# Expert blocks in pairs on two sets of weight buffers, after ten rotated blocks

### What does this kernel compute?

```python
def hier_moe(xf, w_rg, b_rg, w_re, b_re, w1, w3, w2):
    ...
    expert = g_idx * EXPERTS_PER_GROUP + top_i      # two experts of each token
    ...
    counts = jnp.bincount(e_flat, length=N_EXPERTS)
    padded = (counts + MOE_BLOCK - 1) // MOE_BLOCK * MOE_BLOCK
    ...
    def expert_block(args):
        xblk, e = args
        return (jax.nn.silu(xblk @ w1[e]) * (xblk @ w3[e])) @ w2[e]

    yb = lax.map(expert_block, (xb, block_exp)).reshape(R, D)
    out = jnp.zeros((T + 1, D), yb.dtype).at[row_tok].add(yb * row_gate[:, None].astype(yb.dtype))
    return out[:T]
```

### What was edited?

The blocks stand in ascending order of experts, and the guess is experts 0 and 1. Ten blocks rotate through the three sets instead of twelve. After them a loop takes two blocks at a time, the even one on the set `wside` and the odd one on `wslot`, and one indirect DMA gathers the 128 rows of the next pair. The last one or two blocks run in a short loop on `wside` alone, with a gather of 64 rows each. No load in the loops is skipped when the expert repeats. The semaphores of the loads count pieces in three groups (first halves of w1 and w3, second halves, w2) instead of six single pieces. The diff, cut:

```diff
@@ -271,7 +271,7 @@
         third_at = m0 + 3 * D + 256 + 12 * TT
         wthird = [ar_u[:, c * 2048:(c + 1) * 2048] for c in (0, 2, 1)] + [part(third_at + c * 2048, [2048]) for c in range(3)]
         wsets = [wslot, wside, wthird]
-        rotated = 12
+        rotated = 10
 
...
@@ -349,22 +349,24 @@
                           ("gathered", "xt_full", "xt_ready", "gate_full",
                            "up_full", "sg_ready", "h_ready", "htp_full", "ht_ready", "y_ready", "y_written",
                            "w2_done")} for l in range(2)]
-        mload = [[sem(f"mload{c}_{l}") for c in range(6)] for l in range(2)]
-        sload, tload = [sem(f"sload{c}") for c in range(6)], [sem(f"tload{c}") for c in range(6)]
+        mload = [[sem(f"mload{g}_{l}") for g in range(3)] for l in range(2)]
+        sload = [[sem(f"sload{g}_{l}") for g in range(3)] for l in range(2)]
+        tload = [sem(f"tload{g}") for g in range(3)]
         mdone = [[sem(f"mdone{c}_{l}") for c in range(2)] for l in range(2)]
-        stored, piece_free = sem("stored"), sem("piece_free")
+        stored = sem("stored")
 
         block = ctx.enter_context(nc.Block())
         TILES_OF = [TT, LT]
 
-        def loads(l, b, c):
-
-            uses = rotated // 3
+        GROUP = (0, 1, 0, 1, 2, 2)
+
+        def loads(l, b, g):
+
             if b % 3 == 0:
-                return mload[l][c], 16 * (b // 3 + 2)
+                return mload[l][g], 32 * (b // 3 + 2)
             if b % 3 == 1:
-                return sload[c], 16 * ((uses + 1) * l + b // 3 + 2)
-            return tload[c], 16 * (uses * l + b // 3 + 1)
+                return sload[l][g], 32 * (b // 3 + 2)
+            return tload[g], 32 * ((rotated // 3) * l + b // 3 + 1)
         ROUTED = "onehot", "nblk", "cmp"
         ROUTE_SUMS = "logits", "counts", "ranks", "starts", "exp_row", "tab_full"
...
@@ -523,51 +525,47 @@
                 def load(c, e, n=0, wanted=None):
                     dst = wsets[n][c].rearrange("p (k f) -> p k f", k=4 if c < 4 else 2)
                     src = (w1, w3, w2)[c // 2][bass.ds(e + l * NE, 1), c % 2].rearrange("e p k f -> (e p) k f")
-                    sp.dma_start(dst, src, cond=wanted).then_inc((mload[l], sload, tload)[n][c], 16)
-
-                def block_of(b, done, n=0, repeats=False):
+                    sp.dma_start(dst, src, cond=wanted).then_inc((mload[l], sload[l], tload)[n][GROUP[c]], 16)
+
+                def block_of(b, done, n=0):
                     e = sp.value_load(exp_i[0:1, bass.ds(b, 1)], min_val=0, max_val=NE - 1)
-                    wanted = None
-                    if repeats:
-                        wanted = sp.snap(e != sp.value_load(exp_i[0:1, bass.ds(b - 1, 1)], min_val=0, max_val=NE - 1))
                     for c in ORDER:
                         sp.wait_ge([mdone[l][0], q["gate_full"], mdone[l][1], q["up_full"], q["w2_done"], q["w2_done"]][c], done)
-                        if repeats:
-                            sp.sem_inc(piece_free, 1)
-                        load(c, e, n, wanted)
+                        load(c, e, n)
 
                 if l == 0:
                     sp.wait_ge(xc_ready, 2 * KT + 4)
...
-                        load(c, NE - 1)
+                        load(c, 0)
                     sp.wait_ge(o_evac, 2 * (UNITS // 4))
                     for c in (4, 5):
-                        load(c, NE - 2, 1)
+                        load(c, 1, 1)
                     sp.wait_ge(full[3], R_WO + 2)
                     for c in ORDER[:4]:
-                        load(c, NE - 2, 1)
+                        load(c, 1, 1)
                 sp.wait_ge(q["expert"], l + 1)
-                last = sp.value_load(exp_i[0:1, TABW:TABW + 1], min_val=rotated + 3, max_val=NBMAX - 1)
+                last = sp.value_load(exp_i[0:1, TABW:TABW + 1], min_val=15, max_val=NBMAX - 1)
+                pairs = sp.value_load(exp_i[0:1, TABW + 1:TABW + 2], min_val=2, max_val=NBMAX // 2 - rotated // 2)
                 e0 = sp.value_load(exp_i[0:1, 0:1], min_val=0, max_val=NE - 1)
                 for c in ORDER:
-                    sp.wait_ge(mload[l][c], 16)
-                    load(c, e0, wanted=e0 != NE - 1)
+                    sp.wait_ge(mload[l][GROUP[c]], 32)
+                    load(c, e0, wanted=e0 > 0)
                 e1 = sp.value_load(exp_i[0:1, 1:2], min_val=0, max_val=NE - 1)
                 for c in ORDER:
-                    sp.wait_ge(sload[c], 16 * (rotated // 3 + 1) * l + 16)
-                    load(c, e1, 1, wanted=e1 != NE - 2)
+                    sp.wait_ge(sload[l][GROUP[c]], 32)
+                    load(c, e1, 1, wanted=e1 != 1)
                 e2 = sp.value_load(exp_i[0:1, 2:3], min_val=0, max_val=NE - 1)
                 sp.wait_ge(q["xt_tr"], TT * l + TILES_OF[l])
                 for c in ORDER[:3]:
@@ -580,10 +578,14 @@
                     load(c, e2, 2)
                 for b in range(3, rotated):
                     block_of(b, b - 2, b % 3)
-                block_of(rotated, rotated - 2)
-                with sp.Fori(rotated + 1, last + 1) as b:
-                    block_of(b, b, repeats=True)
-                sp.wait_ge(q["w2_done"], 2)
+                block_of(rotated, rotated - 2, 1)
+                block_of(rotated + 1, rotated, 0)
+                with sp.Fori(1, pairs) as i:
+                    block_of(2 * i + rotated, 2 * i + rotated - 1, 1)
+                    block_of(2 * i + rotated + 1, 2 * i + rotated, 0)
+                with sp.Fori(2 * pairs + rotated, last + 1) as b:
+                    block_of(b, b, 1)
+                sp.wait_ge(q["gate_full"], last + 1)
 
             stream("gu1", 11, first=1)
...
@@ -903,52 +905,54 @@
 
                 lo, hi = slice(0, MB), slice(MB, 2 * MB)
 
-                def spread_x(b, pair=None):
-
-                    if pair is None:
-                        pe.wait_ge(q["gathered"], 16 * (b - rotated // 2 + 1))
-                    else:
-                        pe.wait_ge(q["gathered"], 16 * (pair + 1))
-                    part = lo if pair is None or b % 2 == 0 else hi
+                def spread_x(b, part, fetched):
+
+                    pe.wait_ge(q["gathered"], 16 * fetched)
                     nc.tensor.matmul(bank[2][:, 0:MB], xg[part, 0:D:KT], ident[part, part], start=True, stop=True)
                     for k in range(1, KT):
                         tr = nc.tensor.transpose(bank[2][:, k * MB:(k + 1) * MB], xg[part, k:D:KT], ident[part, part])
                     tr.then_inc(q["xt_full"], 1)
 
-                def weights(b, c, held):
-
-                    if held is None:
-                        pe.wait_ge(mload[l][c], 16 * (b - rotated + rotated // 3 + 2))
-                        return wslot[c]
-                    pe.wait_ge(*loads(l, b, c))
-                    return wsets[held][c]
-
-                def up(b, held=None):
-
+                def rotating(b):
+
+                    return wsets[b % 3], lambda g: loads(l, b, g)
+
+                def in_main(n):
+
+                    return wslot, lambda g: (mload[l][g], 32 * n)
+
+                def in_side(n):
+
+                    return wside, lambda g: (sload[l][g], 32 * n)
+
+                def up(b, held, first=False):
+
+                    w, landed = held
                     pe.wait_ge(q["xt_ready"], b + 1)
-                    if held is None or b > 0:
+                    if not first:
                         pe.wait_ge(q["h_ready"], b)
                     for c in range(2):
-                        w1, w3 = weights(b, c, held), weights(b, 2 + c, held)
+                        pe.wait_ge(*landed(c))
                         for k in range(4):
                             flags = dict(start=(c == 0 and k == 0), stop=(c == 1 and k == 3))
-                            ga = nc.tensor.matmul(bank[0][lo, :], xT[:, 4 * c + k, :], w1[:, k * EF:(k + 1) * EF], **flags)
+                            ga = nc.tensor.matmul(bank[0][lo, :], xT[:, 4 * c + k, :], w[c][:, k * EF:(k + 1) * EF], **flags)
                             if k == 3:
                                 ga.then_inc([mdone[l][0], q["gate_full"]][c], 1)
-                            mm = nc.tensor.matmul(bank[0][hi, :], xT[:, 4 * c + k, :], w3[:, k * EF:(k + 1) * EF], **flags)
+                            mm = nc.tensor.matmul(bank[0][hi, :], xT[:, 4 * c + k, :], w[2 + c][:, k * EF:(k + 1) * EF], **flags)
                         mm.then_inc([mdone[l][1], q["up_full"]][c], 1)
 
-                def out(b, held=None):
-
+                def out(b, held, first=False):
+
+                    w, landed = held
                     pe.wait_ge(q["ht_ready"], b + 1)
-                    if held is None or b > 0:
+                    if not first:
                         pe.wait_ge(q["y_ready"], b)
+                    pe.wait_ge(*landed(2))
                     for c in range(2):
-                        w2 = weights(b, 4 + c, held)
                         for k in range(2):
```

(86 more changed lines are left out.)

### Where does the old version spend its time?

How to read it: one execution, slowest core, us unless ns; L and a number is a source line. 1 busy time by engine, 2 the same in 40 slices (tenths; PEclk the granted TensorE clock), 3 DMA queues, 4 the chain that set the end, 5 groups by cost and what they waited for, 6 DMA issues and landing times. The chain is left out here.

```text
span 3064.1 us, 34458 instructions
## 1 busy us (share of the span) xinstructions
PE 2762.5 (90%) x12578; PEld 1804.5 (59%) x12578; DVE 1291.5 (42%) x1999; ACT 805.4 (26%) x1339; POOL 270.1 (9%) x390
## 2 busy tenths in 40 slices
PE   7999989999989999799969988887798978998886
PEld 5888867766767888587743433333664553433332
DVE  5776685655456675702351110102657641111012
ACT  3323235354342232322220000000316630000000
POOL 0111100000001111022101111111000000111110
PEclk9999999999999999899979999998898988999997
DMA  5666522121325566411239999988110058999997
GB/s 209 218 217 227 206 84 74 69 69 60 112 71 203 211 223 232 151 55 55 103 148 420 422 387 399 399 334 357 43 55 1 1 221 354 421 390 401 398 403 291
DMA packets 116868, 666.06 MB, mean 217 GB/s; under 512 B 16158, under 2 KB 20638, under 8 KB 52128
## 3 DMA queue, kind: packets, MB, share of 16 engines
q1 hardware_dynamic: 77024, 536.35, 44.6%
q0 software_dynamic: 33408, 104.90, 9.7%
q10 hardware_dynamic: 6336, 23.50, 2.1%
HBM read 685.38 MB, written 24.38 MB: 232 GB/s over the span
## 5 line engine op out<-in xcount | busy, mean ns | idle before, releaser
L935 PE MATMUL bank<-big 128*64 128x512 f32 x784 | 364.3, 611 | 70.6 <-DMA big<-in_w 68.4
L2274 DVE TENSOR_TENSOR big<-big,bank 64x512 f32<-64x512 f32 x65 | 45.0, 692 | 852.2 <-ACT big L1522 852.2
L938 PE MATMUL bank<-big 128*64 128x512 f32 x848 | 394.0, 611 | 0.0
L935 PEld LDWEIGHTS bank<-big 128*64 128x64 f32 x784 | 105.6, 141 | 308.1 <-issue 306.0
L950 PE MATMUL bank<-big 128*64 128x512 f32 x912 | 240.7, 677 | 29.5 <-DVE big L2278 29.5
L1945 DVE SCALAR_TENSOR_TENSOR tabs<-tabs,tmp 128x1024 f32<-128x1024 f32 x160 | 193.4, 1223 | 173.0 <-DMA tabs<-in_wm 172.6
L1375 ACT ACTIVATE w_high<-slot 128x1024 fp32r<-128x1024 f32 (+1 forms) x138 | 140.9, 1042 | 196.6 <-DMA slot<-in_w 97.7
L2691 POOL DMA_DIRECT2D tabs<-in_wm x160 | 85.1, 532 | 1163.1 <-DVE tabs L1945 722.7
L626 PE MATMUL bank<-u_split,w_low 128*128 128x512 f32 x720 | 177.8, 389 | 0.0
L1522 ACT ACTIVATE big<-bank 64x512 f32<-64x512 f32 x65 | 38.3, 589 | 511.6 <-PE bank L935 511.6
L950 PEld LDWEIGHTS bank<-big 128*64 128x64 f32 x912 | 68.1, 154 | 159.6 <-issue 122.3
(11 more groups left out here) (408 smaller groups left out, 5321.6 us busy)
## 6 DMA issues: line engine op xcount, KB each, us to landing
big<-in_w SPq DMA_DIRECT2D x330, 1024.0 KB, 21.9
slot<-in_w SPq DMA_DIRECT2D x120, 1024.0 KB, 4.8
tabs<-in_wm POOLq DMA_DIRECT2D x160, 512.0 KB, 4.8
ar_u<-in_w SPq DMA_DIRECT2D x24, 1024.0 KB, 19.8
slot<-in_wd SPq DMA_DIRECT2D x16, 1408.0 KB, 6.6
ar_f<-in_w SPq DMA_DIRECT2D x20, 1024.0 KB
tabs<-in_w SPq DMA_DIRECT2D x10, 1024.0 KB
tmp<-in_w SPq DMA_DIRECT2D x10, 1024.0 KB
```

The source lines that it names most:

```text
L935: ga = nc.tensor.matmul(bank[0][lo, :], xT[:, 4 * c + k, :], w1[:, k * EF:(k + 1) * EF], **flags)
L938: mm = nc.tensor.matmul(bank[0][hi, :], xT[:, 4 * c + k, :], w3[:, k * EF:(k + 1) * EF], **flags)
L2274: nc.vector.tensor_tensor(hmul[MB:2 * MB, :], hsil[MB:2 * MB, :], bank[0][MB:2 * MB, :], ALU.mult).then_inc(q["h_ready"], 1)
```

### What were the times without the change?

| | |
|---|---|
| time, median of 3 runs | 3063.92 us (3063.2 to 3068.27) |
| profiled execution, its own time | 3065.89 us |
| its span | 3064.1 us |
| busy share of the span: TensorE, VectorE, ScalarE, GpSimd | 90%, 42%, 26%, 9% |
| packets of the hardware DMA queue that carries the weights | 536.35 MB, 44.6% of the DMA engines' span |
| blocks of experts in both stages together | 65 |

### What was predicted before the run?

The weight stream was taken as the limit in both expert stages, rising from 395 and 396 to about 421 GB/s. First stage: -19, +4 skip, tail about 2 each, net -11; second: -19 +2, net -17; 3036 us, range 3018 to 3053.

### Faster or slower?

Run time went up by 1.1%.

The changed kernel takes 3099.04 us (median, 3097.32 to 3101.34) against 3063.65 us for the kernel before, measured beside it: a ratio of 1.0113, 95% interval 1.01 to 1.0126, so 35 us more. The profiled execution has a span of 3096.9 us. Both expert stages lose the same: the last copy of y in the first stage comes at 2138.85 us instead of 2123.41 although the stage began 1.7 us earlier, and in the second it comes 32.7 us later after a start 15.6 us later. That is 17.1 us for each stage.

A forecast was written before the change was run, and what follows sets the result against it.

The forecast's parts named there:

- the sentence on the order of GpSimd's work: Both expert stages: the pair's gather ahead of the block before's scatter delays the copy of y, counted as nothing.
- the rival in the prediction: Expert loops: rate stays at 395 GB/s because of gathers and scatters, reload costs 16 us; about 3080 us, slower 0.08.
- The other part of that rival: Expert stages: the guesses of experts 0 and 1 may miss as well, within the about 3080 us; slower 0.08.
- The loss of the skip: First expert stage, one repeated expert: closing the gap gives back 11 us, loading 6.29 MB again costs 15; 4 lost.
- the other way round: Stage ends on one set: two last blocks in the first stage, one in the second, about 2 us each.

### Why was the prediction wrong?

It forecast a gain of 28 us, to 3036 us, and the kernel became 35 us slower, 3099.04 us.

**The step that failed** is the sentence on the order of GpSimd's work: that the gather of a pair now stands ahead of the scatter of the block before, that this delays the copy of y (a block's result, which ScalarE copies out of TensorE's bank into the buffer that GpSimd scatters from), and that nothing need be counted because the second product of the next block, which needs the bank that the copy empties, comes a block time later. This looked at one user of the copy and sized nothing.

- In the trace ScalarE works in the order of its program, and there the activation of the next block stands behind the copy of y. Take one stall of the first stage, in the first pair of the loop (blocks 10 and 11). Ahead of the copy of block 10 ScalarE stood idle for 19.14 us; for the last 13.1 of them the product to be copied had ended, and only the scatter was missing. The activation of block 11 ran 0.02 us behind that copy, about 7 us after TensorE had its input ready. The Trainium skill states this order as a rule ("Perfetto Trace Analysis", section "Tensor Engine Instruction (MATMUL, LD_WEIGHTS)": "ACT/DVE/GPSIMD are strict FIFO"), and the trace agrees. With the activation put ahead of the copy, and the scatter left as late as it was, the loop ran at 31.8 us for a pair instead of 35.2, and the kernel took 3046.86 us.
- The delay itself was never sized, and the order alone was not what was new. In the kernel before, a gather of 64 rows also stood ahead of the scatter, with a drain (L2641 is that gather, L2646 the scatter, L2639 and L2659 the copies of their row numbers):

```profile
1854.35 0.18 POOL L2639 COPY idx_u<-tab_u 64x1 uint32 x1 [5.19 <-PE bank L915]
1855.66 0.99 POOL L2641 DMA_INDIRECT big<-rows,idx_u  x1 [1.13 <-issue]
1860.37 0.18 POOL L2659 COPY put_u<-out_u 128x1 uint32 x1 [3.72 <-ACT big L1528]
1864.54 1.01 POOL L2646 DMA_INDIRECT yb<-big,put_u  x1 [3.99 <-issue]
```

  There the gather goes out 3 to 7 us before the y is ready, and 1.6 to 5.7 us pass at the drain. The gather of a pair has to wait longer for its buffer: in that stall until TensorE had taken the rows of block 11, at 1754.2 us, 7.7 us after the y of block 9, the one to be scattered, was ready. Then come 2.3 us to the gather (1.1 in later pairs), 9.2 to the scatter, because the drain for its row numbers lets it go only when the gather has landed (8.2 to 9.1 us after its issue), and 6.7 to its landing: 25.9 us from the ready y to the landed scatter, where a block takes 13.5. With one drain ahead of both, and none between them, the kernel took 3034.33 us.
- Even for the second product the block time was not enough: with the activation put ahead of the copy, this product waited for the copy of y 3.0 us in each pair (26.7 us in nine). The stream hid it there.

**The main cause, shown:** GpSimd held the scatter of one block in each pair behind a gather that could not start yet and had to land first, and through ScalarE's order that stopped TensorE. With the scatter sent ahead of the gather, and nothing else altered, the kernel took 3033.93 us, a ratio of 0.9893 to the kernel before. The order of these two lines is worth 65 us (3099.04 less 3033.93; by the two ratios 68) over 21 pairs in the two stages, 3.1 us for a pair. The stall sits on TensorE, 5.8 us of waiting in 19 of the 21 pairs, and the second product after it takes 5.0 to 6.5 us in the first stage instead of 3.65, at a granted clock of 0.55 in the stall above. Part of that is no loss, as the stream needs 31.7 us for a pair and not 27.

**What was right.** The rate of the loop before, 395 GB/s, was not due to the gathers and scatters: with the order mended two sets hold 422 GB/s with the same rows gathered and scattered beside them. So the rival in the prediction, that the rate would stay at 395 for their sake, is refuted. That the single set held it down fits the waits of its weight queue, 210 of 300 us for pieces to come free; the second set was not run apart from the gather in pairs and the grouped semaphores that came with it, while the skip alone taken out of the kernel before left the rate at 398. The other part of that rival, that the guessed first experts would miss, is refuted too: the changed kernel moved 542.65 MB on the weight queue against 536.35, and the 6.30 MB between them are one block, the reload of the repeated expert (the kernel before with its skip taken out moved the same 542.65). The loss of the skip was put at 4 us, and the kernel before without it took 4 us more (interval 1 to 7).

The forecast was 28 us less, and the kernel with the scatter first is 32 us below the one before. Some of that closeness is luck: from the first activation to the last copy of y the stages became 18.0 and 16.1 us shorter, where the forecast had 11 and 17, and the first stage ends on one block on a single set and the second on two, not the other way round. The sum was that of a stream that is still the limit; in the kernel as changed it was not, since a pair took 35.2 us where the stream needs 31.7.

### What carries over to other kernels?

When a change lets the limit go faster, follow the next longest chain through every engine it passes: for a wait that is said to have slack, ask what stands behind it in the program of the engine that waits, not only who uses its result. When a transfer is made larger or rarer, ask also when it can now start, and what stands behind it in the program until then. On GpSimd, send what another engine waits for before a transfer that is needed only later, above all where a drain stands between the two. And when a stage streams at its full rate except for some slices, both buffers are full there: the wait to look for is then among the engines, not in the stream.

### What was not expected of the hardware?

A drain on GpSimd between two of its indirect DMAs held the second until the first had landed. In the first stage of the changed kernel, after the copy of the row numbers the next issue came 0.91 to 0.93 us later when none of its transfers was in flight (2.11 at the first gather of the loop), and 7.84 to 8.71 us later behind a gather that takes 8.2 to 9.1 us from issue to landing. Behind the last gather of the stage's pairs, which landed in 3.8 us, it came after 3.35. Without a drain between them it came 0.30 us after the gather's row had ended. These are the landing times in the changed kernel, of ten gathers and of six scatters:

```profile
DMA to landing us min/median/max: 8.2/8.5/9.1
...
DMA to landing us min/median/max: 6.5/6.7/6.9
```

The row of an indirect DMA on GpSimd shows only about 1 us, so a chain through such a transfer has to be summed with the time to landing. The Trainium skill says of that row that it ends when the descriptors have been generated, not when the data have moved ("Perfetto Trace Analysis", section "DMA Instruction — SWDGE (GPSIMD)"). The trace agrees: 1.06 us in the row of a gather, 8.5 us to its landing.
